# Moving the one-hot rows of the expert gates from VectorE to ScalarE in a two-layer fp32 transformer kernel

## The diff under test

ScalarE makes `onehot_a` for all four tokens of a group in the first half of the groups, and for three of four in the second half, in two rounds through the same `inv` buffer (two tokens each); before it was two of four throughout. VectorE makes none in the first half and one in the second half; before it was two. The plan's constants are changed with it: a split is taken as 1.4 us instead of 1.28, the product with the gates as 0.3 instead of 0.2, a group as 1.15 instead of 1.75. Evaluated, the new plan puts the first half of the groups in tiles 39 to 85 and the second half in tiles 92 to 123, and the Exp of the second 128 tokens' gates before the group of tile 73 instead of tile 79.

```diff
-SPLIT_US, TILE_US, GROUP_US = 1.28, 2.86, 0.87
+SPLIT_US, TILE_US, GROUP_US = 1.4, 2.86, 0.87
...
-            busy = SPLIT_US + (0.2 if groups else 0) + (1.75 if j in self.group else 0)
+            busy = SPLIT_US + (0.3 if groups else 0) + (1.15 if j in self.group else 0)
...
-                    done = sem("key_distance")
+                    n, done = 3 + (g < GROUPS // 2), sem("key_distance")
                     base = w.value(done)
-                    for i in range(2):
-                        tok = 4 * g + i
-                        fn(inv[:, i * P:(i + 1) * P], c("iota"), ACT.Abs, scale=-1.0,
-                           bias=slots[:, tok:tok + 1]).then_inc(done, 1)
-                    for i in range(2):
-                        act.wait_ge(done, base + i + 1)
-                        tok = 4 * g + i
-                        ins = fn(onehot_a[:, i * P:(i + 1) * P], inv[:, i * P:(i + 1) * P], ACT.Relu,
-                                 scale=slots[:, 3 * T + tok:3 * T + tok + 1],
-                                 bias=slots[:, 2 * T + tok:2 * T + tok + 1])
-                    w.up(done, 2)
+                    for first in (0, 2):
+                        mine = [i for i in (first, first + 1) if i < n]
+                        for i in mine:
+                            if i >= 2:
+                                act.wait_ge(done, base + i + 1)
+                            tok = 4 * g + i
+                            fn(inv[:, i % 2 * P:(i % 2 + 1) * P], c("iota"), ACT.Abs, scale=-1.0,
+                               bias=slots[:, tok:tok + 1]).then_inc(done, 1)
+                        for i in mine:
+                            act.wait_ge(done, base + first + i + 1)
+                            tok = 4 * g + i
+                            ins = fn(onehot_a[:, i * P:(i + 1) * P], inv[:, i % 2 * P:(i % 2 + 1) * P], ACT.Relu,
+                                     scale=slots[:, 3 * T + tok:3 * T + tok + 1],
+                                     bias=slots[:, 2 * T + tok:2 * T + tok + 1])
+                            if first == 0:
+                                ins.then_inc(done, 1)
+                    w.up(done, 2 + n)
                     ins.then_inc(sem("onehot_a_ready"), 1)
...
-                    for i in (2, 3):
-                        tok = 4 * g + i
-                        ts(onehot_a[:, i * P:(i + 1) * P], c("iota"), slots[:, tok:tok + 1],
-                           slots[:, 2 * T + tok:2 * T + tok + 1], ALU.is_equal, ALU.mult)
+                    if g >= GROUPS // 2:
+                        tok = 4 * g + 3
+                        ts(onehot_a[:, 3 * P:], c("iota"), slots[:, tok:tok + 1], slots[:, 2 * T + tok:2 * T + tok + 1],
+                           ALU.is_equal, ALU.mult)
```

## The computation

```python
def peer_ffn(h, w_q, sub_keys, u_tab, v_tab):
    q = (h @ w_q).reshape(B, S, PEER_HEADS, 2, PEER_DQ // 2)
    scores = jnp.einsum('bshpd,hpkd->bshpk', q, sub_keys).astype(jnp.float32)
    s1, i1 = lax.top_k(scores[..., 0, :], PEER_TOPK)
    s2, i2 = lax.top_k(scores[..., 1, :], PEER_TOPK)
...
    top_s, top_pos = lax.top_k(cand_s, PEER_TOPK)
    ids = jnp.take_along_axis(cand_id, top_pos, axis=-1)
    gate = jax.nn.softmax(top_s, axis=-1)
...
        u = u_tab[idx]
        act = jax.nn.gelu(jnp.einsum('thkd,td->thk', u, hx).astype(jnp.float32))
        return jnp.einsum('thk,thkd->td', g * act, v_tab[idx])
```

## Where the time went without the edit

| | |
|---|---|
| median of 3 runs | 3312.08 us (3310.36 to 3312.41) |
| the profiled execution | 3312.08 us, span 3310.4 us |
| TensorE matmul busy | 3036.7 us (92%) |
| VectorE busy | 2245.7 us (68%) |
| ScalarE busy | 1601.9 us (48%) |
| in the two stretches 600 to 650 and 800 to 850 us: PE, DVE, ACT busy of 50 us | 50.00, 44.65, 39.21 and 50.00, 42.60, 40.04; granted clock 1.00 in both |

### Its profile

How to read it: one execution, slowest core, us unless ns; L and a number is a source line. 1 busy time by engine, 2 the same in 40 slices (tenths; PEclk the granted TensorE clock), 3 DMA queues, 4 the chain that set the end, 5 groups by cost and what they waited for, 6 DMA issues and landing times.

```text
span 3310.4 us, 65113 instructions
## 1 busy us (share of the span) xinstructions
PE 3036.7 (92%) x22954; PEld 2911.9 (88%) x22954; DVE 2245.7 (68%) x4716; ACT 1601.9 (48%) x3283; POOL 65.4 (2%) x113
## 2 busy tenths in 40 slices
PE   4987799999999999899999999998968589988898
PEld 4877699999999998799999999998957479976898
DVE  5639359888877774459888877777554348764586
ACT  1110256777644443556777644444532237462484
POOL 2210000000000000000000000000000000000000
PEclk9979799999999999899999999999979599997999
DMA  8940155444455553355444455554500045531453
GB/s 322 410 193 1 59 177 185 153 148 160 141 184 186 187 184 128 117 173 183 153 152 156 148 189 186 187 184 145 171 1 23 0 133 183 172 109 58 140 178 127
DMA packets 137756, 503.33 MB, mean 152 GB/s; under 512 B 15328, under 2 KB 15456, under 8 KB 137344
## 3 DMA queue, kind: packets, MB, share of 16 engines
q1 hardware_dynamic: 122544, 445.57, 40.3%
q0 software_dynamic: 15056, 55.65, 4.3%
HBM read 499.05 MB, written 2.10 MB: 151 GB/s over the span
## 4 chain that ended last, share of the span: by engine, by line
PE 78%; DVE 6%; ACT 4%; issue 2%; DVEq 0%; ACTq 0%
PE PB L483 11%; PE PB L485 11%; PE PB L484 11%; PE PA L485 9%; PE PA L483 9%; PE PA L484 9%; PE PB L473 4%; PE PA L659 4%; DVE w_low L1922 1%; PE PA L785 1%; PE PB L785 1%; PE PA L982 1%; PE PB L556 1%; PE PB L873 1%; DVE BIG L1948 1%
## 5 line engine op out<-in xcount | busy, mean ns | idle before, releaser
L1019 ACT ACTIVATE w_high<-ring 128x512 fp32r<-128x512 f32 x1484 | 927.5, 630 | 952.8 <-PE PA L485 478.2
L1922 DVE TENSOR_TENSOR w_low<-ring,w_high 128x512 fp32r<-128x512 f32 x1484 | 1015.6, 692 | 448.2 <-ACT w_high L1019 424.7
L483 PE MATMUL PB<-h_high,w_low 128*128 128x256 f32 x3536 | 1020.9, 289 | 47.9 <-DVE h_low L1610 36.9
L485 PE MATMUL PB<-h_high,w_high 128*128 128x256 f32 x3536 | 1002.5, 284 | 0.0
L484 PE MATMUL PB<-h_low,w_high 128*128 128x256 f32 x3536 | 1000.7, 283 | 0.0
L483 PEld LDWEIGHTS PB<-h_high,w_low 128*128 128x128 f32 x3536 | 683.1, 193 | 62.0 <-issue 39.4
L483 PE MATMUL PA<-a_high,w_low 128*128 128x256 f32 x2400 | 676.4, 282 | 10.1 <-DVE a_low L1931 10.1
L485 PE MATMUL PA<-a_high,w_high 128*128 128x256 f32 x2400 | 675.7, 282 | 0.0
L484 PEld LDWEIGHTS PB<-h_low,w_high 128*128 128x128 f32 x3536 | 675.3, 191 | 0.0
L485 PEld LDWEIGHTS PB<-h_high,w_high 128*128 128x128 f32 x3536 | 674.1, 191 | 0.0
L484 PE MATMUL PA<-a_low,w_high 128*128 128x256 f32 x2400 | 673.4, 281 | 0.0
(11 more groups left out here) (327 smaller groups left out, 2909.7 us busy)
## 6 DMA issues: line engine op xcount, KB each, us to landing
ring<-tiles SPq DMA_DIRECT2D x842, 512.0 KB, 3.3
BIG<-ada POOLq DMA_DIRECT2D x96, 512.0 KB, 14.0
BIG<-skew POOLq DMA_DIRECT2D x4, 512.0 KB, 4.3
X<-x SPq DMA_DIRECT2D x1, 1024.0 KB, 5.7
skew<-BIG POOLq DMA_DIRECT2D x1, 1024.0 KB, 7.0
out<-X SPq DMA_DIRECT2D x4, 256.0 KB, 2.0
con<-consts SPq DMA_DIRECT2D x1, 853.0 KB, 8.7
BIG<-masks POOLq DMA_DIRECT2D x1, 768.0 KB, 6.2
```

The source lines that it names most:

```text
L483: mm(dst, lhs_l, high, start=start, stop=False, skip_group_check=True)
L485: return mm(dst, lhs_h, high, start=False, stop=stop, skip_group_check=True)
L1019: fn(tile_half(w_high, s, b), ring[:, at:at + HALF], ACT.Identity).then_inc(sem("high_ready"), 1)
L1922: tt(tile_half(w_low, s, b), ring[:, at:at + HALF], tile_half(w_high, s, b).bitcast(F32), ALU.subtract).then_inc(sem("low_ready"), 1)
```

## A guess before measuring

TensorE was taken to bound both expert stages. Stalls of 1.3 to 1.4 us a pair, 16 pairs, two layers, gave 43 us, the second half 2 us more: 3357 us predicted, range 3334 to 3370.

## On the chip

New time over old: 1.0144, so slower.

| | before | after |
|---|---|---|
| median | 3311.22 us (3309.44 to 3312.41, 4 runs) | 3359.2 us (3356.9 to 3359.79, 4 runs) |
| ratio after to before | | 1.0144, 95% interval 1.0127 to 1.0162 |
| span of the profiled execution | 3310.4 us | 3353.6 us |
| VectorE, ScalarE busy | 2245.7, 1601.9 us | 2192.1, 1719.0 us |
| ScalarE busy of 50 us, 600 to 650 and 800 to 850 us | 39.21, 40.04 | 44.30, 49.53 |

The change makes the kernel 1.4% slower. The last line of the table is the expert "up" stage, measured in the trace from the start of the last matmul of the key scores to the start of the first matmul of the "down" stage that reads `a_low`. It is longer by 22.3 and by 20.8 us, 43.1 us together, and the span of the profiled execution by 43.2. So the loss is in these two stages. (The medians are 48.0 us apart.

A forecast was written before the change was run, and what follows sets the result against it.

The forecast's parts named there:

- The main cause: First half, both expert stages: two more ScalarE tokens cost about 1.37 us, so TensorE stalls; 43 us over both layers.
- The size of the two stalls: Each pair in the first half: first group stalls TensorE about 0.95 us, second another 0.35; sum 1.3 to 1.4 us.
- the slack: First spread of a pair: ScalarE's Relus end at 664.24 us, TensorE wants them at 664.69, so 0.45 us to spare.
- The third token of the second half: ScalarE: 0.7 to 0.8 us a tile against 0.71 us idle; 0 to 0.1 us on 64 tiles, 2 us.
- VectorE's saved time: Expert stages: 0.6 us a group saved on VectorE lies off the path, as TensorE executes the same matmuls; no gain.
- the Exp moves: Second token tile's Exp goes from tile 79 to 73, again a pair's second group; table loads cost about the same.
- The strongest objection: ScalarE's closer overlap or early splits let the slack absorb the extra tokens: about 3310 us; within 0.2% given 0.05.

The follow-up runs named there:

- run 99: Not a follow-up run: in "an engine may run 99% busy at no cost" run is a verb and 99% a busy share; nothing was changed or measured under it.

## Review

### Why the prediction was right

The prediction was 3357 us; the kernel took 3359.2 us against 3311.22 before (ratio 1.0144). The mechanism was right. That the number came within 3 us is in part luck, as a gain and two costs that the forecast did not have nearly cancelled. Its steps one by one:

- **The main cause: ScalarE delivers its operand `onehot_a` too late for TensorE's spread, in the first half of the groups.** Shown. Each pair of groups (three tiles) took 11.87 us instead of 10.42, so 1.45 us more. With all work left on the same engines, but both operands of the first spread of each pair (`onehot_a` and VectorE's `onehot_b`) made one tile earlier in the programs of the two engines, the pair took 10.62 us and the kernel 3319.28 us: 40 of the 48 us were back. With only VectorE's operand early the pair still took 11.87 us and the kernel 3354.8, so VectorE's was not the late one in the changed kernel.
- **The size of the two stalls.** The forecast was 0.95 us at the first spread of a pair and 0.35 at the second, 1.3 to 1.4 together. In TensorE's timeline the first came 1.14 us later and the second 0.30. The first was taken too small, in part because the slack was read as 0.45 us from the chain of waits, which has the spread at 664.69 us; in the timeline it starts at 664.61, and the slack is 0.37. Of the 1.14 us, 1.04 lie behind ScalarE's half-tile split (3.75 us from its start to the spread, against 2.71). The rest lies ahead of it, where the second spread, which now had to wait, shows 1.16 us in the timeline against 1.05.
- **The marginal cost is not the work moved but the work less the slack.** With three tokens on ScalarE in the first half instead of two, the two stages took 19 us longer, with the fourth 31.6 us more. The slack in front of the first spread was used up by the third.
- **The third token of the second half costs 0 to 0.1 us a tile, 2 us in all.** The stages show nothing: 426.1 and 426.1 us with it, 425.6 and 427.2 without, and the spreads stay 3.71 us apart. ScalarE was busy 49.54 of 50 us there and TensorE 50.00.
- **VectorE's saved time gives nothing back.** That held for the moved work itself. VectorE was busy 53.6 us less in the whole kernel, and TensorE never waited for it in these stages of the changed kernel.
- **What the prediction missed: the new plan alone is a gain.** Its sum had no term for where the groups fall, except that the Exp moves. With the plan changed and no token moved the kernel took 3301.3 us (ratio 0.9970, 0.9956 to 0.9983), each stage 3.5 us less. The last group moves from tile 126 to 123, and TensorE's wait of 2.44 us for `a_low` at the start of the "down" products is gone.
- **What it missed on the other side.** In the two stages the late operand cost 50.6 us (902.8 against 852.2 with two tokens in the first half), not 43. Of these, 45.2 us lie between the first and the last spread of the first half, and 5.1 ahead of the first spread, where the forecast had nothing (118.3 us behind the last scores, against 115.7 and 115.8 in the two layers). The plan gave 6.9 us back, not 0. So the forecast of about 45 us was a net of terms that were wrong in opposite ways.

The strongest objection had been that overlapping instructions or early splits would absorb the extra tokens. The timeline had told the overlap already: of two Abs of 0.39 us each the second starts 0.3 us behind the first, and the sum used starts, not durations. The Trainium skill, page "ScalarE: Activation LUTs", section "What ACT_TABLE_LOAD costs", gives an ACTIVATE with one pointer operand as 280 ns + 0.833 ns a column, 93 ns more for a second such operand, and 93 ns of overlap between neighbours; for 128 columns that comes to an estimate of 387 and 480 ns, and the trace agrees (median 388 and 481 ns, starts 0.30 us apart for the Abs).

One explanation that looked as good was that ScalarE simply had too much to do. It falls by two measurements: with three tokens a group in the second half ScalarE was busy 49.5 of 50 us and cost nothing in the stage, and with both operands early it did four tokens a group at 48.97 of 50 us with TensorE busy 49.51. The Trainium skill, page "Perfetto Trace Analysis", section "Identifying the Most-Contended Engine", takes the engine with the highest occupancy as the one to improve, and judges TensorE by the busy time of its weight loads (or its share of peak FLOPs) instead of its matmuls. By the weight loads, that is TensorE in the second half of the changed kernel (50.00 of 50 us against ScalarE's 49.53) and ScalarE in the first (44.30 against 42.87), and the runs bear out both. With three tokens in the first half the same comparison names TensorE (46.99 against 43.23), though ScalarE's late operand still cost 0.5 us a pair; so the wait in front of the spread has to be looked at as well. The same page, section "Optimization Strategy", says to find the gaps of the engine that should be saturated, see what blocks it, and make that dependency start sooner or complete faster; this the runs bear out, with the addition that both operands had to start sooner. Moving `onehot_a` alone gave 3351.67 us, as the splits that it displaced made VectorE's `onehot_b` end 0.10 us ahead of a spread that was again 1 us late.

Open: with both operands early the kernel is still 18 us above the plan alone (3319.28 against 3301.3), of which the traces put 12.3 us in the two stages. Against the kernel with two tokens in the first half and the same second half it is 12.9 us: 3.0 ahead of the first spread, and 9.7 between the first and the last spread of the first half. There an ordinary pair takes 0.2 us more, and the two pairs around the Exp 2.0 us more together in each layer. Why was not tested. The rest of the 18 us shows in the medians alone: the spans of the two profiled executions differ by 11.6 us (3313.6 and 3302.0).

### What to carry to other kernels

When work moves to another engine, look at one iteration of its timeline instead of its share of busy time: which of its instructions the bounding engine waits for, what stands in front of it in program order, and how much earlier than needed it ends. Only the excess over that slack is paid, once for each time it happens, and an engine may run 99% busy at no cost as long as each of its results still comes before it is needed. Read both times of a slack from the same view. A step that needs operands from two engines has two such slacks; an early operand on one side helps only if what it pushes back doesn't make the other side late.

### What the runs showed that was not expected

- Making `onehot_a` of the first group of each pair one tile earlier in ScalarE's program made the total hardly better, though it was ready 3 us early: TensorE's wait passed to VectorE's operand within 0.1 us.
- Where in the stage the last group is placed is worth 2.4 us a layer at the hand-over to the next stage. That is the larger part of the 3.5 us a layer that the new constants gained.
- What the first group of a stage costs was in no forecast: with four tokens on ScalarE its spread starts 2.5 us later in each layer than with two.
- A table load on ScalarE shows 1.28 us, and the next ACTIVATE starts 1.29 us after its start (717.92 and 719.21 us in the trace before); no further pause shows there.
